# Output product of a decoder layer: eight block products replaced by seven (Strassen's scheme, Winograd's form)

## What was changed

`merged` (transposed, tokens on columns) and `w_out` are cut in 2x2 blocks; `sub` is made from seven block products (P1 to P7) in place of eight.

- Right side: four sums of blocks of `w_out` (`q_sum0` to `q_sum3`, 1024x1024 each, in DRAM) are made by 16 DMAs issued on GpSimd during the earlier stages, one after every 12 jobs, 8 of them accumulating.
- Left side: the sums of blocks of `merged` are made by VectorE, the first in place from the sixth merge iteration on, and split by ScalarE and VectorE into `s_hi`, `s_lo` (over `x_hi`, `x_lo`) and, later, into `end_hi` and `merged_r`.
- The product has 56 jobs of 12 matmuls, 672 in all, over all eight PSUM banks, unrolled. VectorE makes the low parts of 42 of them, GpSimd those of 14 (`POOL_LOW`).
- The residual is loaded in 16 pieces; VectorE combines the products into `z`.
- Row blocks 2 and 3 are complete, and normalised, before the last jobs; row blocks 0 and 1 come at the end.

```diff
 M_ITERS, M_JOBS = 8, 12
-O_ITERS, O_JOBS = 4, 8
+O_UNITS, O_JOBS = 2, 56
...
+O_UNITS, O_JOBS = 2, 56
+HALF = KT // 2
+QUAD = D // 2
 WARM_UP = 40
 AHEAD = 2
+SUMS, SUMS_APART = 16, 3
...
-LN_SPLIT = (1024, 896, 896, 1408)
+P1, P6, P7, P5, P4, P2, P3 = range(7)
+FIRST_JOB = (0, 16)
+QUARTER_JOB = (32, 36)
+LAST_JOB = (40, 48)
+BANKS = {P1: (0, 1), P6: (2, 3), P7: (4, 5), P5: (6, 7), P2: (0, 1), P3: (2, 3)}
+POOL_LOW = (0, 1, 16, 17, 18, 32, 33, 34, 35, 40, 42, 44, 46, 48)
+LN_ROWS = (2, 3, 0, 1)
+END_HIGH = (17, 19, 21, 23, 25, 27)
+LN_SPLIT = (D, D, 896, 1408)
 LN_FIRST = 1024
+def bank_o(product, unit, t):
+    return 4 + 2 * unit + t if product == P4 else BANKS[product][t]
+def fill_o(product, unit):
+    return {P1: unit, P6: unit, P7: unit, P5: unit, P4: 2, P2: 2 + unit, P3: 2 + unit}[product]
+def o_steps():
+    steps = []
+    for n in range(O_UNITS):
+        for q in range(16):
+            k, h = divmod(q, 2)
+            steps += [(FIRST_JOB[n] + q, (P1, P6, P7, P5)[c], n, t, ((k, SEQ * (c % 2)),), k == 0, k == HALF - 1)
+                      for c in (2 * h, 2 * h + 1) for t in range(2)]
+    for n in range(O_UNITS):
+        for q in range(4):
+            steps += [(QUARTER_JOB[n] + q, P4, n, t, ((2 * q, 0), (2 * q + 1, SEQ)), q == 0, q == 3) for t in range(2)]
+    for n in range(O_UNITS):
+        apart = HALF - (2, 3)[n]
+        order = [(k, t, c) for k in range(apart) for t in range(2) for c in range(2)]
+        order += [(k, t, c) for t in range(2) for c in range(2) for k in range(apart, HALF)]
+        steps += [(LAST_JOB[n] + k, (P2, P3)[c], n, t, ((k, SEQ * c),), k == 0, k == HALF - 1) for k, t, c in order]
+    seen = set()
+    last_use = {s[0]: i for i, s in enumerate(steps)}
+    for i, (q, product, n, t, parts, first, last) in enumerate(steps):
+        yield q, product, n, t, parts, first, last, q not in seen, i == 0 or last_use[steps[i - 1][0]] == i - 1
+        seen.add(q)
+O_STEPS = list(o_steps())
...
+        def low_ready(engine, q):
+            if q < 0:
+                engine.wait_ge(lo_done, JOB_O + q + (1 - PRO_JOBS + 4))
+            elif q in POOL_LOW:
+                engine.wait_ge(lo_done, JOB_O + (1 - PRO_JOBS + 4) + POOL_LOW.index(q))
+            else:
+                engine.wait_ge(lo_done_dve, sum(n not in POOL_LOW for n in range(q + 1)))
...
-            def load_o(n, q):
-                return lambda t: [part for k in range(2)
-                                  for part in halves(t[:, 512 * k:512 * k + 512], w_out_v[:, 2 * q + k, bass.ds(n * 512, 512)])]
+            def load_o(q):
+                if q < QUARTER_JOB[0]:
+                    n, (k, h) = q // 16, divmod(q % 16, 2)
+                    sources = ((b11, k), (q2, k)) if h == 0 else ((q3, k), (q1, k))
+                elif q < LAST_JOB[0]:
+                    n, m = divmod(q - QUARTER_JOB[0], 4)
+                    sources = (q4, 2 * m), (q4, 2 * m + 1)
+                else:
+                    n, k = divmod(q - LAST_JOB[0], 8)
+                    sources = (b21, k), (b22, k)
+                return lambda t: [part for c, (w, k) in enumerate(sources)
+                                  for part in halves(t[:, SEQ * c:SEQ * c + SEQ], w[:, k, SEQ * n:SEQ * n + SEQ])]
...
+            def jobs_o():
+                sp.wait_ge(summed, 16 * SUMS)
                 for q in range(O_JOBS):
-                    job(job_o(n), False, q, load_o(n, q))
-                    if first and q == 4:
+                    low_ready(sp, q - RING)
+                    for dst, src in reversed(list(load_o(q)(raw[:, q % RING, :]))):
+                        sp.dma_start(dst, src).then_inc(raw_in[q % RING], 16)
+                    if q == 8:
                         sp.wait_ge(full[3], fills_m(3, M_ITERS))
-                    if first and q >= 4:
-                        sp.dma_start(z[:, q - 4, :], x_v[q - 4]).then_inc(x_in[q - 4], 16)
-                if first:
-                    sp.dma_start(g_row[:], ln_g.partition_broadcast(P)).then_inc(row_in, 16)
-                    sp.dma_start(b_row[:], ln_b.partition_broadcast(P)).then_inc(row_in, 16)
+                    if 8 <= q < 16:
+                        load_x(0, q - 8)
+                    if 16 <= q < 32 and q % 2 == 0:
+                        load_x(1, (q - 16) // 2)
+                    if q == 38:
+                        sp.wait_ge(full[7], fills_o(7) + 2)
+                        sp.dma_start(g_row[:], ln_g.partition_broadcast(P)).then_inc(row_in, 16)
+                    if q == 40:
+                        sp.dma_start(b_row[:], ln_b.partition_broadcast(P)).then_inc(row_in, 16)
+            def load_x(n, piece):
+                r, column = piece % NR, QUAD * (piece // NR) + SEQ * n
+                sp.dma_start(z[:, r, column:column + SEQ], x_v[r, :, column:column + SEQ]).then_inc(x_in[n], 16)
             iter_a(0, RING)
...
+            sums = [(dst[:, part], src[:, part], add) for part in (slice(0, HALF // 2), slice(HALF // 2, HALF))
+                    for dst, src, add in ((q1, b11, False), (q3, b22, False), (q1, b12, True), (q3, b12, True),
+                                          (q2, q1, False), (q2, b22, True), (q4, q2, False), (q4, b21, True))]
+            apart = SUMS_APART
+            for n, (dst, src, add) in enumerate(sums):
+                with pool.Fori(n * apart, (n + 1) * apart) as i:
+                    for s in range(RING):
+                        low(w_lo[:, s, :], s, w_hi[:, s, :], i * RING + (PRO_JOBS + s))
+                if n:
+                    pool.wait_ge(summed, 16 * n)
+                if add:
+                    nc.gpsimd.dma_start(dst, src, accum_op=ALU.add).then_inc(summed, 16)
+                else:
+                    nc.gpsimd.dma_start(dst, src).then_inc(summed, 16)
+            with pool.Fori(SUMS * apart, (JOB_O - PRO_JOBS) // RING) as i:
                 for s in range(RING):
                     low(w_lo[:, s, :], s, w_hi[:, s, :], i * RING + (PRO_JOBS + s))
+            for q in POOL_LOW:
...
+            def pair_high(n):
+                ks = slice(2 * n, 2 * n + 2)
                 act.wait_ge(full[3], fills_m(3, M_ITERS - 1) + 1)
-                nc.scalar.activation(x_hi[:, lo:hi, :], merged[:, lo:hi, :], ACT.Copy).then_inc(merged_hi_ready, 1)
...
+            def sums_high(n):
+                ks = slice(2 * n, 2 * n + 2)
+                act.wait_ge(s_sums, 2 * n + 2)
+                nc.scalar.activation(s_hi[:, ks, 2:4, :], s_sum[:, ks, 2:4, :], ACT.Copy).then_inc(s_sums_high, 1)
...
+            def end_high(n):
+                part, ks = divmod(n, 2)
+                ks = slice(4 * ks, 4 * ks + 4)
+                rows = slice(HALF + ks.start, HALF + ks.stop)
+                if part == 2:
+                    act.wait_ge(s_four, ks.stop // 4)
+                    dst, src = merged_r[:, ks, 0:2 * P], merged[:, ks, 2 * P:SEQ]
+                else:
+                    act.wait_ge(full[3], fills_m(3, M_ITERS))
+                    dst, src = end_hi[:, part, ks, :], merged[:, rows, 2 * P * part:2 * P * part + 2 * P]
+                nc.scalar.activation(dst, src, ACT.Copy).then_inc(end_hi_ready, 1)
+            def jobs_o():
+                for q in range(O_JOBS):
+                    if q + AHEAD < O_JOBS:
+                        high(JOB_O, q + AHEAD)
+                    if q == 1:
+                        sums_high(2)
+                    if q == 3:
+                        pair_high(3)
+                    if q == 4:
+                        sums_high(3)
+                    if q in END_HIGH:
+                        end_high(END_HIGH.index(q))
+                    if q in (FIRST_JOB[0] + 14, FIRST_JOB[1] + 14):
+                        copy_one((q - 14) // 16)
+                    if q == 41:
+                        act.wait_ge(row_in, 32)
+                        act.wait_ge(free[7], fills_o(7) + 3)
+                        nc.scalar.activation(ps_scores[:], g_row[:, 0:LN_FIRST], ACT.Copy)
+                        row_root(0)
+                    if q == 42:
+                        nc.scalar.activation(ps_turn[:], b_row[:, 0:SEQ], ACT.Copy)
+                        nc.scalar.activation(ps_out[:], b_row[:, SEQ:LN_FIRST], ACT.Copy).then_inc(rows_copied, 1)
+                    if q == 44:
+                        row_root(1)
...
+            def left_parts(n):
+                ks, ends = slice(2 * n, 2 * n + 2), slice(HALF + 2 * n, HALF + 2 * n + 2)
+                return ks, merged[:, ks, 0:2 * P], merged[:, ks, 2 * P:SEQ], merged[:, ends, 2 * P:SEQ]
+            def left_base(n):
+                ks, x11, x21, x22 = left_parts(n)
+                dve.wait_ge(merged_ready, HALF + 2 * n + 2)
+                nc.vector.tensor_tensor(x21, x21, x22, ALU.subtract).then_inc(s_base, 1)
+                dve.wait_ge(s_base, 2 * n + 1)
+                nc.vector.tensor_tensor(x21, x21, x11, ALU.subtract).then_inc(s_base, 1)
+            def left_sums(n):
```

(210 more changed lines are left out.)

190 lines of the change are left out of this document (99 added, 91 removed).

## The computation

```python
h = einsum('bsd,de->bse', x, w_in)                       # 512 tokens, D = 2048
# qa, ka, va, gate_a | qb, kb, vb, gate_b | mg_a, mg_b = split(h); two attention branches o_a, o_b
y_a = (o_a * silu(gate_a)) @ w_pa                        # 1024 -> 2048
y_b = (o_b * silu(gate_b)) @ w_pb                        #  512 -> 2048
merged = sigmoid(mg_a + b_gate[0]) * y_a + sigmoid(mg_b + b_gate[1]) * y_b
sub = merged @ w_out                                     # (512 x 2048) @ (2048 x 2048)
out = layer_norm(2 ** 0.25 * x + sub, ln_g, ln_b)
```

## Where the time went without the edit

| what | value |
|---|---|
| time, median of 3 runs | 1423.33 us (1423.08 to 1423.74) |
| the profiled execution's own time | 1423.16 us |
| its span in the trace | 1421.4 us |
| TensorE matmul busy | 1400.0 us, 98% |
| VectorE busy | 373.7 us, 26% |
| ScalarE busy | 505.9 us, 36% |
| GpSimd busy | 704.0 us, 50% |
| bytes moved | 141.02 MB, 99 GB/s over the span |

### Its profile

How to read it: one execution, slowest core, us unless ns; L and a number is a source line. 1 busy time by engine, 2 the same in 40 slices (tenths; PEclk the granted TensorE clock), 3 DMA queues, 4 the chain that set the end, 5 groups by cost and what they waited for, 6 DMA issues and landing times.

```text
span 1421.4 us, 20258 instructions
## 1 busy us (share of the span) xinstructions
PE 1400.0 (98%) x6692; PEld 1184.2 (83%) x6692; DVE 373.7 (26%) x733; ACT 505.9 (36%) x694; POOL 704.0 (50%) x534
## 2 busy tenths in 40 slices
PE   9999999999999999999999999999999999999996
PEld 7888888878988988988898888888888888888885
DVE  4865665642031012203101101010010100410116
ACT  5456455433342343344234322222222222412122
POOL 4533443455445545545453555455553555554446
PEclk9999999999999999999999999999999999999999
DMA  8422322242233323223242333243332433383223
GB/s 253 129 60 74 88 69 55 71 143 76 79 89 86 92 78 104 66 80 96 81 116 65 89 100 110 68 118 89 94 113 74 118 89 86 117 270 104 90 74 119
DMA packets 191674, 141.02 MB, mean 99 GB/s; under 512 B 17296, under 2 KB 179344, under 8 KB 190736
## 3 DMA queue, kind: packets, MB, share of 16 engines
q1 hardware_dynamic: 191632, 140.47, 34.3%
HBM read 136.21 MB, written 4.19 MB: 99 GB/s over the span
## 4 chain that ended last, share of the span: by engine, by line
PE 91%; DVE 4%; issue 2%; ACT 1%; POOL 0%; DMA 0%; POOLq 0%; DVEq 0%; SPq 0%; ACTq 0%
PE acc L1014 83%; PE ps_out L1094 2%; PE ps_out L1085 1%; PE ps_scores L1038 1%; PE ps_scores L1014 1%; PE ps_scores L1031 1%; PE ps_turn L1068 1%; PE ps_out L1014 1%; PE ps_turn L1073 0%; ACT probs_a L464 0%; DVE probs_a L761 0%; DVE q_a L722 0%; DMA raw<-xT 0%; ACT L464 0%; DVE q_a L726 0%
## 5 line engine op out<-in xcount | busy, mean ns | idle before, releaser
L430 POOL TENSOR_TENSOR w_lo<-raw,w_hi 128x512 fp32r<-128x512 f32 x260 | 342.2, 1316 | 705.8 <-ACT w_hi L457 691.7
L1014 PE MATMUL acc<-x_hi,w_hi 128*128 128x512 f32 x1216 | 479.3, 394 | 2.6 <-DVE q_a L723 2.6
L1014 PE MATMUL acc<-x_hi,w_lo 128*128 128x512 f32 x1216 | 474.3, 390 | 0.0
L1014 PE MATMUL acc<-x_lo,w_hi 128*128 128x512 f32 x1216 | 473.9, 390 | 0.0
L457 ACT ACTIVATE w_hi<-raw 128x1024 fp32r<-128x1024 f32 x256 | 267.7, 1056 | 446.9 <-PE acc L1014 433.5
L431 POOL TENSOR_TENSOR w_lo<-raw,w_hi 128x512 fp32r<-128x512 f32 x260 | 355.8, 1369 | 0.0
L1014 PEld LDWEIGHTS acc<-x_hi,w_lo 128*128 128x128 f32 x1216 | 228.3, 188 | 48.5
L1014 PEld LDWEIGHTS acc<-x_hi,w_hi 128*128 128x128 f32 x1216 | 228.5, 188 | 46.6 <-DVE q_a L723 3.2
L1014 PEld LDWEIGHTS acc<-x_lo,w_hi 128*128 128x128 f32 x1216 | 228.5, 188 | 43.6
L1014 PE MATMUL acc<-w_hi,x_hi 128*128 128x384 f32 (+1 forms) x512 | 185.3, 362 | 0.0
L1014 PE MATMUL acc<-w_hi,x_lo 128*128 128x384 f32 (+1 forms) x512 | 185.2, 362 | 0.0
(11 more groups left out here) (160 smaller groups left out, 1071.1 us busy)
## 6 DMA issues: line engine op xcount, KB each, us to landing
raw<-w_in SPq DMA_DIRECT2D x384, 128.0 KB, 2.2
raw<-w_in SPq DMA_DIRECT2D x256, 96.0 KB, 2.5
raw<-w_out SPq DMA_DIRECT2D x128, 128.0 KB, 2.9
raw<-w_in SPq DMA_DIRECT2D x64, 192.0 KB, 2.7
raw<-w_pa SPq DMA_DIRECT2D x64, 128.0 KB, 2.3
raw<-xT SPq DMA_DIRECT2D x8, 512.0 KB, 4.7
raw<-w_in SPq DMA_DIRECT2D x64, 64.0 KB, 2.2
raw<-w_pb SPq DMA_DIRECT2D x64, 64.0 KB, 2.5
```

Source lines behind the costliest of these rows:

```text
L430: nc.gpsimd.tensor_tensor(dst[:, left], raw[:, slot, left], hi[:, left].bitcast(F32), ALU.subtract)
L1014: ins = nc.tensor.matmul(into[:, 0:cols], s, m, start=start and k == 0, stop=stop and k == n - 1)
```

## A guess before measuring

TensorE, busy throughout 1220 to 1320 us, was taken to bound the stage. 1423.3 - 21.4 (matmuls) + 4 (TensorE waits) + 0.5 (sums of `w_out`) + 0.5 (end) = 1407 us, range 1400 to 1417.

## Measured

Run time stayed within half a per cent, down by 0.24%.

| | before | after |
|---|---|---|
| time, median of 7 runs | 1423.33 us (1423.03 to 1424.45) | 1419.84 us (1418.53 to 1422.39) |
| ratio | | 0.9976, 95% interval 0.9964 to 0.9987 |
| profiled execution, its span | 1423.16, 1421.4 us | 1419.84, 1418.0 us |
| TensorE matmul busy | 1400.0 us | 1383.9 us |
| VectorE, ScalarE, GpSimd busy | 373.7, 505.9, 704.0 us | 475.2, 536.2, 665.3 us |

The kernel is 3.5 us faster, where 16.3 were predicted. First the stretches of the changed kernel through the output product, in the same columns as the earlier trace rows: length, busy us and instructions of TensorE matmul, weight load, VectorE, ScalarE and GpSimd, TensorE's clock, the DMA engines' busy share, GB/s.

The account below looks back on a forecast made before the run.

Parts of the forecast that it names:

- A matmul costs 0.223 us, and 96 of them are gone, -21.4 us.: Output product on TensorE: 96 of 768 matmuls go, all on the path setting the end, 96 x 0.223 = -21.4 us.
- From a slot's release to its use there are three jobs, 8 us, of which splitting takes 2.6.: Weight slots, output product: three jobs, 8 us, from release to use, 2.6 for splitting; within the +4 us allowed for waits.
- VectorE, filled to 143 of 150 us, comes late at times, around the combining and at the early normalisation, +4 us.: Output product: VectorE has 143 us of work in a 150 us stage; its in-order lateness makes TensorE wait, +4 us.
- The end stays as long, +0.5 us.: After the last matmul: previously 11.2 us of row-block work; two row blocks still follow the last products, +0.5 us.
- The sums of `w_out` in the earlier stages cost 0.5 us.: Earlier stages: the sums load the DMA queues and GpSimd, where GpSimd is half idle; 0.5 us allowed.
- The strongest way to slower, VectorE pacing the stage at 3.1 us a job.: Output product: VectorE's low parts take 2 us, the stage 175 us, giving 1427 us; slower by any way had chance 0.06.
- The sum, -16.4 us in all.: Whole kernel: -21.4 for matmuls, +4 for waits, +0.5 for sums of `w_out`, +0.5 for the end, giving 1407 us.

Follow-up runs that it names:

- the kernel with two transfers: Changed kernel with each output-product job, from the fifth on, loaded by 2 transfers of 256 KB over 128 partitions, not 4 of 128 KB: 1408.01 us, ratio 0.9893.

## Afterwards

### Why the prediction was wrong

**The main cause.** The change was to save 96 matmuls, and it did; the stage then ran short of weights. Its loads were cut into halves of 64 partitions, and in that shape the full DMA engines moved 239 GB/s. A job of the kernel before lasted 5.4 us for 512 KB of weights, 97 GB/s; now each lasts 2.7 us and needs the same 512 KB, 194 GB/s. In jobs 8 to 15 it also brings 256 KB of the residual, 291 GB/s, and later jobs bring more of it and 2 MB of gain and bias rows. The ring of four weight slots ran empty, and TensorE waited 5.0 us for low parts that were waiting for loads; another 4.0 us it waited for VectorE. With the same bytes in transfers of 128 partitions (from the fifth job on) the engines moved 337 GB/s and the kernel took 1408.0 us, 15.2 less than before (ratio 0.989, 0.988 to 0.991), within 1 us of the 1407 that had been predicted. That it is the shape, and neither the number of transfers nor the queue that issues them, is shown by two more kernels: four transfers of 128 partitions took 1408.6 us, and four of 64 partitions issued from two queues took 1422.0, with the engines full at 237 GB/s.

The Trainium skill, SBUF — State Buffer, "Door 1: The DMA port swizzle", states that partitions 0 to 63 reach only 8 of the 16 ports through which DMA enters SBUF, and so half the bandwidth. The rule is on a single transfer, and here halves of both kinds are in flight together. The trace agrees in direction, 239 against 337 GB/s, and not in size. In both figures some of the bytes are the residual's, over 128 partitions. DMA: Bandwidth & Descriptors, "Rules for kernel authors", in the same skill, states that spreading transfers over issuing engines brings no bandwidth and only saves issue time; the kernel with the second queue agrees.

**Point by point.**

- *A matmul costs 0.223 us, and 96 of them are gone, -21.4 us.* Right: 174.5 us for 768 of them before is 0.227 each, -21.8.
- *From a slot's release to its use there are three jobs, 8 us, of which splitting takes 2.6.* This step failed. It left 5.4 us for a load, and the sum had no term for loads that take longer. Between 1256 and 1272 us a transfer took 0.60 us to issue and landed 4.5 us after its issue (medians), so the four of a job take about 3 x 0.60 + 4.5 = 6.3 us, an estimate, and with 2.3 us of splitting 8.6. ScalarE waited 63.7 us for loads and TensorE 5.0 us behind them, one stretch of half clock cost 1.7 us, and 2.3 us more were lost in the stage without a row that itemises them. With VectorE's share (next point) the stage lost 14.9 us in place of 4. With the loads by 128 partitions TensorE's gaps were 3.0 us and the stage lost 3.8 us in all.
- *VectorE, filled to 143 of 150 us, comes late at times, around the combining and at the early normalisation, +4 us.* The wait came, at the second of these places. One low part had its high part at 1368.1 us, but VectorE went from one low part at 1365.3 us to this one at 1374.7 through the row blocks, and TensorE waited 4.0 us; the half clock behind it cost 1.7 us, for which there was no term. VectorE was less full than thought: busy 123.5 of 170 us, its low part 1.24 us and not the 1.5 estimated. Moving that low part to GpSimd alone gave 1419.1 us against 1419.8, which can't be told apart: TensorE then waited 1.9 us for GpSimd and 1.95 us for a bank that VectorE had yet to empty. The weights had landed in time in both kernels, so this wait is not the feed's. No run took the early normalisation off VectorE.
- *The end stays as long, +0.5 us.* Wrong in size: 13.5 us against 11.2, +2.3, in the changed kernel and in that with the loads by 128 partitions alike. Two row blocks do come last, but each with two new 512-column parts, so VectorE adds and takes statistics twice for each; 2 x 0.7 us of it stands behind the previous row block. No run took this apart; it is read from the chain.
- *The sums of `w_out` in the earlier stages cost 0.5 us.* Within what can be seen: 33.6 MB more moved there, and between 400 and 1200 us TensorE is without a gap in both traces. The product began 1.2 us later, but this start differs by 1.8 us among kernels that are the same up to it.
- *The strongest way to slower, VectorE pacing the stage at 3.1 us a job.* It didn't come. The stage was slow by way of its loads.
- *The sum, -16.4 us in all.* In the trace with the loads by 128 partitions the same terms were -21.8 for the matmuls, +3.8 for the stage, +2.3 for the end and -0.1 for the start of the product, -15.8. So close a hit is in part luck: the end was 1.8 us dearer than forecast, and small errors the other way made up for most of it.

### What to carry to other kernels

A change that takes work off the bounding engine raises the rate of everything that feeds it: work out the bytes per us that the shortened stage asks for, its largest moment included, and hold it against what the DMA engines showed when they were full, in the same shape of transfer. Where a slot must be loaded and split between its release and its next use, put the load's own time, from first issue to last landing, into that budget. A busy share of 1.0 is not yet the limit of the bytes; see whether the transfers span all partitions. When an experiment mends two things at once (fewer transfers, another shape), run one that mends each alone before naming the cause.

### What the runs showed of the hardware

- Full DMA engines moved 237 to 239 GB/s with weight transfers of 64 partitions and 330 to 337 with 128. The issue on SyncE took 0.60 us for the former in this stage (median) and 0.33 to 0.43 for the latter, which looked like an issue limit and was not one.
- TensorE's clock fell to half (1.2 GHz) for 3.4 us behind a wait of 1.8 us and behind one of 4.0; behind one of 1.6 us at 1282 us, and one of 2.25 us in the kernel with two transfers, it stayed at 1.0. A wait can so cost 1.7 us more than its length.
- VectorE and GpSimd slowed each other. A pass over 128x1024 in SBUF by VectorE and GpSimd's low parts beside it, and the same pass with GpSimd idle, in the changed kernel (start, length, engine):

```profile
1366.80 1.96 DVE L1271 SCALAR_TENSOR_TENSOR z<-z,meanvar,g_row 128x1024 f32<-128x1024 f32 x1
1368.79 2.20 DVE L1274 SCALAR_TENSOR_TENSOR z<-z,rstd,b_row 128x1024 f32<-128x1024 f32 x1
...
1375.87 1.28 DVE L1271 SCALAR_TENSOR_TENSOR z<-z,meanvar,g_row 128x1024 f32<-128x1024 f32 x1
```
```profile
1365.29 2.38 POOL L532 TENSOR_TENSOR w_lo<-raw,w_hi 128x512 fp32r<-128x512 f32 x1 [1.04 <-ACT w_hi L577]
1367.64 2.27 POOL L533 TENSOR_TENSOR w_lo<-raw,w_hi 128x512 fp32r<-128x512 f32 x1
```

  Alone they take 1.28 us each. The Trainium skill, SBUF — State Buffer, "Who interferes with whom", states that a VectorE instruction with two SBUF inputs contends with a GpSimd one that reads SBUF; the trace agrees, by 0.7 to 1.1 us an instruction.
